# A hybrid decoder trunk on eight cores: row tiles of the norm among the latents' heads, gate and output in one stage, token lists by one-hot products

### What is the reference?

```python
h = rmsnorm(x, mix_norm_g)                       # x (16, 2048, 1024)
cols = h @ w_in
gate_rw, gate_mla = sigmoid(cols[..., g1]), sigmoid(cols[..., g2])       # 1024 each
y_rw  = rwkv7_mix(c_rw, ...)                     # 8 heads of 64
y_mla = mla_mix(c_q, c_kv, c_kr, cos, sin, ...)  # 8 heads, latents 384 and 256
merged = gate_rw * (y_rw @ w_branch_rw) + gate_mla * (y_mla @ w_branch_mla)
x = x + merged @ w_out
h2 = rmsnorm(x, ffn_norm_g)
# group top-1 of 4, expert top-2 of 8 in it; each expert's tokens in whole blocks
expert = g_sel * 8 + top_i
y = (silu(h2[tok] @ w_gate[e]) * (h2[tok] @ w_up[e])) @ w_down[e]        # 32 experts, width 256
out = rmsnorm(x + sum_k gate_k * y_k, final_norm_g)
```

### Which lines change?

Norm's tiles become steps of the lat stage: eight stand ahead of the first latents, eight among the heads of token blocks 0 and 1. Only three constants and the vectors are loaded ahead of x, the others behind the fourth tile's step. Gate and out become one stage, tail, with the gate weights of all eight j in SBUF: first token blocks 0 and 1 of all j, then blocks 2 and 3 with twelve output steps among them, then the rest. The router's product is made for each tile. `tokd` and its scatters are gone: in the experts GpSimd makes 64 one-hot tables of a token's place in its block, VectorE 128 of its block (scaled by row and by tile number), and 64 TensorE products sum them to the lists `XI`. The first four weight gathers are issued ahead of that. Further parts of the diff follow from these.

```diff
+        m = Mem(nc, "g", mix0, hi)
+        self.MT = [m.new(f"MT{i}", 4096, BF16) for i in range(3)]
+        self.yrw = [m.new(f"yrw{i}", 2048, BF16) for i in range(2)]
+        self.yml = [m.new(f"yml{i}", 2048, BF16) for i in range(2)]
+        self.wg = [[m.new(f"wg{k}_{j}", 1024, BF16) for j in range(8)] for k in range(2)]
+        self.wbr = [m.new(f"wbr{j}", 512, BF16) for j in range(8)]
+        self.wbm = [m.new(f"wbm{j}", 512, BF16) for j in range(8)]
...
-    STAGES = [(b, s) for b in range(NB) for s in ("norm", "lat", "mix", "gate", "out")] + [(0, "experts"), (0, "final")]
+    STAGES = [(b, s) for b in range(NB) for s in ("lat", "mix", "tail")] + [(0, "experts"), (0, "final")]
...
-        for n in CONST_NAMES:
-            e.now.dma_start(out=self.c[n][:], in_=self.cd[n]).then_inc(*dma("consts"))
+        for n in FIRST_CONSTS:
+            e.now.dma_start(out=self.c[n][:], in_=self.cd[n]).then_inc(*dma("first_consts"))
         for n in PV_NAMES:
-            e.now.dma_start(out=self.pv[n][:], in_=self.wd[n]).then_inc(*dma("consts"))
-        e.now.dma_start(out=self.TID[:], in_=self.tokid).then_inc(*dma("consts"))
-        e.now.dma_start(out=self.brt[:], in_=self.wd["b_rt"].partition_broadcast(128)).then_inc(*dma("consts", ("consts",)))
-        e.wait_ge(*self.T.at("zi"))
-        zero = self.tokd.rearrange("(k p f) o -> k p (f o)", k=8, p=128)
-        for k in range(8):
-            e.now.dma_start(out=zero[k], in_=self.ZI[:]).then_inc(*dma("tok_zero", *([("tok0",)] if k == 7 else [])))
-
-    def pool_setup(self, e):
-        e.now.dma_start(out=self.waup[:], in_=self.wd["wa_up"]).then_inc(*self.T.dma("lora", ))
-        e.now.dma_start(out=self.gup[:], in_=self.wd["g_up"]).then_inc(*self.T.dma("lora", ("lora",)))
+            e.now.dma_start(out=self.pv[n][:], in_=self.wd[n]).then_inc(*dma("first_consts", *([("first",)] if n == PV_NAMES[-1] else [])))
...
+    def front_order(self):
+
+        def rows(tiles):
+            for i in tiles:
+                yield "norm", i
+                yield "flip", i
+                if i != tiles[0]:
+                    yield "turn", i - 1
+            yield "turn", tiles[-1]
+
+        def heads(tt, tiles=()):
+            for q in range(4):
+                if tiles:
+                    yield "norm", tiles[q]
+                yield "heads", tt * 4 + q
+                if tiles:
+                    if q:
+                        yield "turn", tiles[q - 1]
+                    yield "flip", tiles[q]
+            if tiles:
+                yield "turn", tiles[-1]
+
+        yield from rows(range(0, 4))
+        yield from rows(range(4, 8))
+        yield from (("lat", 0), ("tab", 0), ("lat", 1), ("tab", 1))
+        yield from heads(0, range(8, 12))
+        yield from (("lat", 2), ("tab", 2))
+        yield from heads(1, range(12, 16))
+        yield from (("lat", 3), ("tab", 3))
+        yield from heads(2)
+        yield from heads(3)
...
+        for kind, tt in self.front_order():
+            if kind == "norm" and tt + 3 < 16:
+                self.sp_rows(e, b, tt + 3)
+            if b == 0 and kind == "norm" and tt == 3:
+                for n in CONST_NAMES:
+                    if n not in FIRST_CONSTS:
+                        e.now.dma_start(out=self.c[n][:], in_=self.cd[n]).then_inc(*dma("consts"))
+                e.now.dma_start(out=self.brt[:], in_=self.wd["b_rt"].partition_broadcast(128)).then_inc(*dma("consts", ("consts",)))
...
+        e.wait_ge(*self.T.at("xt", b * 16 + 15))
...
+    def tail_order(self):
+
+        for j in range(8):
+            for tt in range(2):
+                yield "gate", 2 * j + tt, j, tt
+        done = 0
+        for u in range(16):
+            yield "gate", 16 + u, u % 8, 2 + u // 8
+            while done < (u + 1) * 3 // 4:
+                yield "out", done, 0, 0
+                done += 1
+        for i in range(done, 22):
+            yield "out", i, 0, 0
...
+        branches(0)
+        branches(1)
+        e.now.dma_start(out=self.wrt[:].rearrange("p (c n) -> p c n", c=8), in_=self.wd["w_rt"].rearrange("(c p) n -> p c n", p=128)).then_inc(*dma("w_rt", ("w_rt", b)))
+        e.now.dma_start(out=self.g_gf[:], in_=self.wd["g_ffn"].partition_broadcast(128)).then_inc(*dma("g_ffn", ("g_ffn", b)))
+        e.wait_ge(*at("w_gate", b, 6))
+        for i in range(3):
+            g = b * 16 + i
+            e.now.dma_start(out=self.g_x[i % 3][:], in_=self.x[g * 128:(g + 1) * 128, :]).then_inc(*dma(f"x_again{i % 3}", ("xx", g)))
+        for kind, n, j, tt in self.tail_order():
+            if kind == "gate" and j == 7 and tt < 2:
+                e.wait_ge(*at("b2", b, 7, tt))
+                branches(tt + 2)
+            if kind == "out":
+                i = n
+                if 3 <= i < 16:
+                    g = b * 16 + i
+                    e.wait_ge(*at("acc", g - 3))
+                    e.now.dma_start(out=self.g_x[i % 3][:], in_=self.x[g * 128:(g + 1) * 128, :]).then_inc(*dma(f"x_again{i % 3}", ("xx", g)))
+                if 2 <= i < 18:
+                    g = b * 16 + i - 2
+                    e.wait_ge(*at("acc", g))
...
+    def pool_tail(self, e, b):
         dma, at = self.T.dma, self.T.at
         for j in range(8):
-            p = j % 2
             js = slice(j * 128, (j + 1) * 128)
-            if j >= 2:
-                e.wait_ge(*at("b2", b, j - 2, 3))
-            e.now.dma_start(out=self.wg[0][p][:].rearrange("p (c n) -> p c n", c=8), in_=self.win[:, :, GRW0 + j * 128:GRW0 + (j + 1) * 128]).then_inc(*dma(f"w_gate{p}"))
-            e.now.dma_start(out=self.wg[1][p][:].rearrange("p (c n) -> p c n", c=8), in_=self.win[:, :, GML0 + j * 128:GML0 + (j + 1) * 128]).then_inc(*dma(f"w_gate{p}"))
...
+    def pe_tail(self, e, b):
+        inc, at, R = self.T.inc, self.T.at, self.R_t
+        hTv = self.hT[:].rearrange("p (q c t) -> p q c t", q=4, c=8)
+        for kind, n, j, tt in self.tail_order():
+            if kind == "out":
+                self.pe_out(e, b, n)
+                continue
+            yrv = self.yrw[tt % 2][:].rearrange("p (c t) -> p c t", c=4)
+            ymv = self.yml[tt % 2][:].rearrange("p (c t) -> p c t", c=4)
             e.wait_ge(*at("w_gate", b, j))
-            for tt in range(4):
-                sl = slice(tt * 512, (tt + 1) * 512)
-                for k in range(2):
-                    w = self.wg[k][p][:].rearrange("p (c n) -> p c n", c=8)
-                    pt = self.take(e, R, ("g", k, b, j, tt))
-                    for c in range(8):
-                        ins = e.on(e.eng.matmul(out=pt[:, :], lhsT=w[:, c, :], rhs=hTv[:, c, sl], start=c == 0, stop=c == 7))
-                    ins.then_inc(*inc("gate_pe", ("g", k, b, j, tt)))
-                w = self.wbr[p][:].rearrange("p (c n) -> p c n", c=4)
-                if j == 0:
-                    e.wait_ge(*at("yin", b, tt))
-                pt = self.take(e, R, ("b1", b, j, tt))
-                for c in range(4):
-                    ins = e.on(e.eng.matmul(out=pt[:, :], lhsT=w[:, c, :], rhs=yrv[:, c, sl], start=c == 0, stop=c == 3))
-                ins.then_inc(*inc("gate_pe", ("b1", b, j, tt)))
-                w = self.wbm[p][:].rearrange("p (c n) -> p c n", c=4)
...
+            e.wait_ge(*at("w_out", b))
+        if i < 16:
+            g = b * 16 + i
+            MT = self.MT[i // 4 % 3][:].rearrange("p (c t) -> p c t", c=8)
+            if i % 4 == 0:
+                e.wait_ge(*at("MT", b, (14, 15, 23, 31)[i // 4]))
+            for half in range(2):
+                pt = self.take(e, R, ("wo", g, half))
+                for c in range(8):
+                    ins = e.on(e.eng.matmul(out=pt[:, :], lhsT=MT[:, c, i % 4 * 128:(i % 4 + 1) * 128], rhs=wov[:, c, half * 512:(half + 1) * 512], start=c == 0, stop=c == 7))
+                ins.then_inc(*inc("out_pe", ("wo", g, half)))
...
+        if 2 <= i < 18:
+            t = (i - 2) % 4
+            g, G = b * 16 + i - 2, b * 4 + (i - 2) // 4
+            xT = self.g_xT[(i - 2) % 2][:].rearrange("p (c t) -> p c t", c=8)
+            if t == 0:
+                self.take(e, self.R_l, ("lgT", G))
+            if i == 2:
+                e.wait_ge(*at("wrtg", b))
+            pt = self.R_l.bank(("lgT", G))
+            e.wait_ge(*at("x1Tc", g, 1))
+            for c in range(8):
+                ins = e.on(e.eng.matmul(out=pt[0:36, t * 128:(t + 1) * 128], lhsT=wrt[:, c, :], rhs=xT[:, c, :], start=c == 0, stop=c == 7))
...
-        for q in range(4):
-            G = b * 4 + q
-            e.wait_ge(*self.T.at("SR", G))
-            for n in range(8 * G, 8 * G + 8):
-                e.now.indirect_dma_start(out=self.tokd[:, :], out_offset=bass.IndirectOffsetOnAxis(ap=self.SR[:, n:n + 1], axis=0),
-                                     in_=self.TID[:, n // 2:n // 2 + 1], in_offset=None).then_inc(*self.T.dma("tok_scatter", ("tok", n)))
...
-        e.wait_ge(*at("tok", 63))
-        e.wait_ge(*at("TR"))
```

(156 more changed lines are left out.)

437 lines of the change are left out of this document (183 added, 254 removed).

### What does the profiler show before the change?

How to read it: one execution, slowest core, us unless ns; L and a number is a source line. 1 busy time by engine, 2 the same in 40 slices (tenths; PEclk the granted TensorE clock), 3 DMA queues, 4 the chain that set the end, 5 groups by cost and what they waited for, 6 DMA issues and landing times.

```text
span 3027.9 us, 56184 instructions; the slowest of 8 cores (2977.5 to 3027.9 us)
## 1 busy us (share of the span) xinstructions
PE 2137.9 (71%) x22823; PEld 1078.8 (36%) x22823; DVE 1458.3 (48%) x2666; ACT 1555.5 (51%) x3050; POOL 746.8 (25%) x1011
## 2 busy tenths in 40 slices
PE   1887777777859984188777777786999318888800
PEld 1333444444424441133344444442444104444400
DVE  3454555555524353255455555552435333334478
ACT  2437777777833241243777777783334104444533
POOL 0002223322111012100222322211101144445254
PEclk9999899999979997599989999998999659999955
DMA  8443325323244488645333532325358749766599
GB/s 179 80 131 79 68 65 83 72 62 67 59 86 39 74 181 82 154 77 140 73 66 65 83 72 62 66 59 91 34 86 176 75 171 305 255 228 218 197 281 350
DMA packets 233428, 362.69 MB, mean 120 GB/s; under 512 B 111176, under 2 KB 177224, under 8 KB 226896
## 3 DMA queue, kind: packets, MB, share of 16 engines
q0 software_dynamic: 120608, 174.69, 28.2%
q1 hardware_dynamic: 112560, 184.39, 23.4%
HBM read 441.31 MB, written 149.19 MB: 195 GB/s over the span
## 4 chain that ended last, share of the span: by engine, by line
PE 46%; ACT 18%; DMA 14%; DVE 11%; issue 6%; another core or an unknown queue 2%; SPq 1%; POOLq 1%; POOL 1%; DVEq 0%; ACTq 0%
PE ps L1626 7%; PE ps L757 5%; ACT r_ePT L1568 4%; PE ps L2008 4%; PE ps L1545 3%; DMA g_x<-x 3%; PE ps L1302 3%; DMA a_x<-x 3%; DMA e_XA<-x1s 2%; DMA e_W<-wbf,e_WI 2%; PE ps L2031 2%; PE ps L1557 2%; PE ps L1638 2%; PE ps L1633 2%
## 5 line engine op out<-in xcount | busy, mean ns | idle before, releaser
L1568 ACT ACTIVATE r_ePT<-ps 128x512 bf16<-128x512 f32 (+3 forms) x640 | 318.0, 540 | 211.6 <-PE ps L1545 119.9
L1626 PE MATMUL ps<-p_hT,g_wg 128*128 128x512 bf16 x1024 | 235.3, 383 | 54.7 <-DMA g_wbm<-w_bml 54.7
L1545 PE MATMUL ps<-r_QT,r_KT 128*128 128x512 bf16 (+3 forms) x640 | 236.1, 374 | 36.0 <-ACT r_PT L1045 16.5
L1557 PE MATMUL ps<-r_ePT,r_V 128*128 128x512 bf16 (+3 forms) x640 | 233.4, 367 | 7.9 <-DVE ro_ym L1589 4.2
L2008 PE MATMUL ps<-e_W,e_XT 128*128 128x512 bf16 x760 | 186.9, 390 | 48.7 <-DMA e_W<-wbf,e_WI 27.8
L1656 ACT ACTIVATE g_t<-ps 128x512 f32<-128x512 f32 x128 | 76.4, 597 | 267.1 <-PE ps L1626 267.1
L757 PE MATMUL ps<-p_hT,r_wrkv 128*128 128x512 bf16 x768 | 207.5, 419 | 4.0 <-DVE r_zk L1155 3.8
L1669 DVE SCALAR_TENSOR_TENSOR g_t<-g_t,ps 128x512 f32<-128x512 f32 x128 | 88.1, 688 | 252.5 <-PE ps L1633 241.2
L684 POOL TENSOR_TENSOR r_S<-r_tmp,r_GC 128x128 f32<-128x128 f32 x128 | 64.4, 503 | 492.2 <-DVE r_tmp L1226 470.3
L2142 DVE CAST e_Y<-ps 128x512 bf16<-128x512 f32 x95 | 65.7, 691 | 210.3 <-PE ps L2031 93.9
L1626 PEld LDWEIGHTS ps<-p_hT,g_wg 128*128 128x128 bf16 x1024 | 100.9, 99 | 179.0 <-issue 60.8
(11 more groups left out here) (326 smaller groups left out, 5380.0 us busy)
## 6 DMA issues: line engine op xcount, KB each, us to landing
wbf<-w_all POOLq DMA_DIRECT2D x32, 1536.0 KB, 10.9
ysd<-e_Y SPq DMA_DIRECT2D x95, 256.0 KB
a_x<-x SPq DMA_DIRECT2D x32, 512.0 KB, 5.9
g_x<-x SPq DMA_DIRECT2D x32, 512.0 KB
x1s<-o_acc SPq DMA_DIRECT2D x32, 512.0 KB
e_XA<-x1s SPq DMA_DIRECT2D x32, 512.0 KB
out<-f_OT SPq DMA_DIRECT2D x32, 512.0 KB
qd<-m_Qs SPq DMA_DIRECT2D x64, 128.0 KB, 2.1
```

The lines of the kernel that those rows point to most:

```text
L1545: ins = e.on(e.eng.matmul(out=pt[:, c0:512], lhsT=self.KTm[:, kb * 128:(kb + 1) * 128], rhs=self.QT[(h * 4 + qt) % 3][:, c0:512], start=Tr ...
L1557: e.on(e.eng.matmul(out=po[:, c0:512], lhsT=V[:, kb, h % 2 * 64:h % 2 * 64 + 128], rhs=self.PT[n % NPT][:, c0:512], start=kb == 0, stop=kb ...
L1568: e.on(e.eng.activation(out=self.PT[n % NPT][:, c0:512], in_=RS.bank(("s", b, n))[:, c0:512], func=AF.Exp, scale=ATT_SCALE)).then_inc(*inc ...
L1626: ins = e.on(e.eng.matmul(out=pt[:, :], lhsT=w[:, c, :], rhs=hTv[:, c, sl], start=c == 0, stop=c == 7))
```

### What were the times without the change?

| quantity | value |
|---|---|
| time, median of 3 runs | 3060.34 us (3045.57 to 3222.47) |
| the profiled execution's own time; its span | 3029.41 us; 3027.9 us |
| PE, ACT, DVE, POOL busy | 2137.9, 1555.5, 1458.3, 746.8 us |
| DMA moved | 362.69 MB, mean 120 GB/s |
| spans of the 8 cores | 2977.5 to 3027.9 us |
| stages of batch 0: norm, lat, mix, gate, out end at | 87, 216, 858, 1049, 1236 us |
| stages of batch 1: norm, lat, mix, gate, out end at | 1295, 1427, 2069, 2256, 2441 us |
| first expert product on the chain; end of the experts | about 2501 us; about 2850 us |

### Did it help?

Change in run time: -4.1%.

The changed kernel takes 2923.56 us (median of 4 runs) beside 3052.95 us for the kernel before on the same chip; the ratio of undisturbed runs is 0.959, 95% interval 0.952 to 0.966. The medians here take in slower executions, in which a die was granted a lower clock; the ratios leave them out. Its profiled execution took 2924.55 us, with a span of 2922.7 us on core 0, the slowest.

| stretch | before, batch 0 / 1 | after, batch 0 / 1 | saved in both |
|---|---|---|---|
| norm and lat | 216.7 / 191.5 | 209.8 / 194.7 | 4 |
| mix | 641.7 / 640.0 | 648.4 / 647.8 | -14 |
| gate and out | 377.6 / 374.0 | 307.3 / 308.5 | 136 |
| plan, up to the first expert product | 60.1 | 74.1 | -14 |
| experts, final | 375.4, 151.0 | 374.8, 157.3 | -6 |

A forecast was written before the change was run, and what follows sets the result against it. The prediction took transfers and stage ends, more than TensorE, to bound the kernel where the change acts. It summed 3060 - 170 (gate and output) - 48 (norm) + 12 (tables) to 2852, rounded up to 2860 us, range 2795 to 2940.

The forecast's parts named there:

- the 200 foretold: Whole kernel: the saving implied by a forecast of 2860 us from a starting time of 3060 us.
- 3060 - 170 - 48 + 12: Whole kernel, us: starting time, minus gate and output saving, minus norm saving over both batches, plus net table cost.
- The scatters clog the queues that x, x1 and h2 need: Output stage: 4-byte token scatters clog these transfers' queues, the rate falling from 258 to 38 GB/s about 1105 us.
- The joined stage takes 290 us for the 378 of gate and output: Gate and output: 260 us TensorE work, 20 first weights, some 10 closing chain; 85 us less per batch, 170 in all.
- The worry over the gate weights being wanted twice as fast: Gate's first half: possible new stalls, for which 2852 us was rounded up to 2860.
- Moving eight norm tiles under the latents and the constants behind x gives 30 us and 18 us: DMA-bound norm stage: eight of sixteen row tiles move under latents' TensorE work; saves 30 us first batch, 18 second.
- The tables cost 32 us, 12 net: Start of experts: 128 VectorE comparisons at 0.25 us, in series with the first gather, partly hidden by early weight gathers.
- The rival named in the prediction: Joined stage DMA-bound by memory-slow stores, tables 60 us, no tail saving, near 3080 us; within 2% 0.05, slower 0.02.

### Why the prediction held, and where its steps were off

The prediction was 2860 us, from 2795 to 2940; the kernel takes 2924 us. The direction and the range held, and the saving, 129 us by the medians and some 125 by the ratio, is under two thirds of the 200 foretold. (The prediction's terms, 3060 - 170 - 48 + 12, add up to 2854 and not to its 2852, which changes nothing.)

The main cause of the measured outcome is the removal of the 64 scatters of token numbers. With the token lists by one-hot products alone, and all else as before, the kernel took 2927.18 us, 0.967 of the kernel before (0.962 to 0.972), and the full change 0.959 (0.952 to 0.966). With the scatters put back into the changed kernel, their list read by nobody, the ratio was 0.9995.

- "The scatters clog the queues that x, x1 and h2 need": right, but not all of it. With the scatters held back until the output stage's work was done, that work took 124.4 us instead of the 159.5 of the kernel before, so that clogging cost 35 us in batch 0 (and 42 in batch 1, where the work took 166.5 us). The rest, which the prediction did not see, is the scatters' own time: 97.2 us for a row of 32, 3.04 us each, while they are issued every 1.27 us, and the stage cannot end before GpSimd has drained. In the kernel before 26 us of batch 0 and 17 us of batch 1 were that and nothing else. The row that told it was in its chain of waits, right behind scatters: "1213.84 22.10 POOLq L505", GpSimd's drain.
- The Trainium skill, "DMA: Bandwidth & Descriptors", section "Anatomy of one DMA", puts the fixed cost of a DMA at about 2.0 us, most of it the wait for the write's receipt, with descriptor generation small. Here a row of 32 indirect DMAs of 128 elements needed 3.04 and 2.72 us each, and the end came 57 us behind the last issue, where a row of 16 in the kernel before ended 17 us behind its last: the time behind the last issue is no constant of 2 us. The measurement decides.
- "The joined stage takes 290 us for the 378 of gate and output": it takes 307 and 308. The term mis-sized is TensorE's work, put at 260 us for the low clock in the stage before; it is 270.6 us. To it come 21 us of waiting for the first weights, as foretold, and 14 us in the closing chain instead of 10. The larger error is what the saving was ascribed to. With the token lists by products and the two stages kept apart, they take 317.7 and 314.7 us, TensorE busy 271 of them, and there is next to nothing for the joining to fill: 10 and 6 us. The worry over the gate weights being wanted twice as fast was for nothing: once the first weights are there, TensorE is busy 230.3 of 232 us.
- "Moving eight norm tiles under the latents and the constants behind x gives 30 us and 18 us": the front, norm and latents together, gave 7 and -3. This is the step that failed. The latents do start 27 and 14 us sooner, but the blocks of heads with tiles among them take 40 and 42 us a round, latents included, instead of 29.4. The prediction looked for room on TensorE and put VectorE's part at nothing. Over the latents of the kernel before VectorE was busy 68.38 of 129 us, but that is an average, and in a block of heads it was 11.5 of 12.9 us, as the two windows of that kernel show:

```profile
87.00:216.00 129.00, 112.60 (x466) 49.56 (x464) 68.38 (x108) 52.46 (x86) 6.17 (x8) 0.97 0.45 108
...
126.80:139.70 12.90, 11.02 (x52) 4.83 (x51) 11.50 (x19) 4.77 (x8) 0.00 (x0) 1.00 0.33 114
```

With all tiles ahead of the latents again the front took 197.8 and 189.2 us and the whole 2915.84 us, no slower. And the 7 us that the front did give are no more than the lists gave it by themselves: with them alone it took 208.5 us, without the zero fills of the old list ahead of x, against 209.8 in the changed kernel. The 198 us with all tiles ahead say that the split constants and the missing barrier between norm and latents are worth 11 us in batch 0, and that the interleaving took them back.
- "The tables cost 32 us, 12 net": they take 37.4 us, and the stretch up to the first expert product is 14 us longer. The comparison was put at 0.25 us and costs 0.29: the records say 607 and 365 ns, but the two of a pair overlap, and 64 pairs follow each other at 0.58 us. VectorE is busy all of the 37.4 us and GpSimd, with its own 64 tables, 37.34 of them; which of the two sets the pace was not told apart. The rows are, of the changed kernel, a window and by tile (min/median/max ns, first and last start):

```profile
2343.00:2380.40 37.40, 10.06 (x56) 7.16 (x56) 37.40 (x129) 0.00 (x0) 37.34 (x65) 0.50 0.43 158
```

```profile
L2204 DVE TENSOR_SCALAR oh_b<-c_iota,e_sdb,e_pc x64: 605/607/748, 2343.0 to 2379.7; 128x96 bf16<-128x96 f32 x64
L2205 DVE TENSOR_SCALAR oh_b<-c_iota,e_sdb x64: 364/365/378, 2343.4 to 2380.0; 128x96 bf16<-128x96 f32 x64
```

```profile
L2036 POOL TENSOR_SCALAR oh_p<-c_iota,e_sdp x64: 592/593/612, 2343.7 to 2380.2; 128x128 bf16<-128x128 f32 x64
```

- Not foreseen, 14 us in mix and 6 in final. In mix the granted clock of the profiled core was 0.89 where the core profiled before had 0.93 and 0.92; cores 4 to 7 of the same execution had 0.91 to 0.93 for it. The change does not touch the work of mix (TensorE's and VectorE's busy times are within 2%). With all norm tiles ahead of the latents, the rest being the changed kernel, mix took the 640 us of the kernel before, at the higher clock of that profiled core:

```profile
197.80:837.00 639.20, 498.43 (x8528) 267.17 (x8528) 341.02 (x638) 475.48 (x960) 167.32 (x295) 0.93 0.42 68
```

So the 14 us go with the clock of the core that was profiled and not with the change; why it was granted less is open. The 6 us in final were not followed further.

The rival named in the prediction, slow stores by the memory's doing and a time near 3080 us, fell with the output stage of the kernel that makes the lists by products and keeps its stages: 125.0 and 124.2 us instead of 185.5 and 183.5.

### What carries over to other kernels?

Price an indirect DMA of single elements by its time to completion in a row, not by its issue: 64 of them were worth 3 to 4% of this kernel. Of the 120 us that its two output stages lost by them, 77 went to other transfers that crawled beside them and 43 to stage ends that waited for the issuing engine's drain. A long drain on the chain of waits names that second cost. Before work is moved under another engine's, read the windows of the very steps that it goes between, for every engine that it uses; an average over the stage hid that VectorE was full there.

### What did the runs show of the hardware?

- Indirect stores of 128 elements of 4 bytes to DRAM took 2.7 to 3.0 us each in a row of 32, 21 to 24 ns an element, at a busy share of the DMA engines of 0.02 or less and an issue every 1.27 us (2.6 to 3.1 us over the eight cores in batch 0). Rows of 16 varied more: 36 us to the stage's end in the kernel before, 2.2 us each, and 46 us on core 6 of the changed kernel with its scatters back, 2.9 each, behind eight others. The end came 17, 27 and 57 us behind the last issue for the 16, the other 16 and the 32, and behind that issue's own packets the profile has none. Which unit holds them was not found: descriptor making, the writes' receipts and the drain were not told apart. The Trainium skill, "DMA: Bandwidth & Descriptors", section "Specifications", says that transfers under 512 B are done as read-modify-write; no run here shows whether that is the cause.
- Beside them the loads of x and the stores of x1 and h2 in the output stage of the kernel before fell from over 250 GB/s to between 36 and 170, mostly about 100 or less, while the DMA engines stayed busy for most of the time. In the joined stage, where the stores are spread over 230 us, the same scatters left a 24.74 us store on the chain of core 1 and nothing that the chain of core 6 shows.
- VectorE's records of one kind of instruction can overlap: comparisons of 96 elements are recorded with 607 ns (two per-partition scalars) and 365 ns (one of them a constant), yet a pair follows the next in 0.58 us. GpSimd's of 128 elements took 593 ns.
